# Expert rows gathered as 1 KB quarters and turned into columns by VectorE's block transpose; gate and up weights laid eight rows to a partition

**Trace summary.** One profiled execution on the slowest core, in us unless ns is written; L12 is line 12 of the kernel. 1 busy time (PEld: TensorE's weight loads), 2 busy tenths in 40 slices (PEclk: granted clock), 3 DMA queues, 4 the chain that ended last, 5 costly groups with the idle time before them and its releaser, 6 DMA issues.

```text
span 2276.2 us, 48350 instructions
## 1 busy us (share of the span) xinstructions
PE 2180.9 (96%) x20312; PEld 1797.5 (79%) x20313; DVE 749.2 (33%) x1810; ACT 366.7 (16%) x864; POOL 577.7 (25%) x828
## 2 busy tenths in 40 slices
PE   8999997998896999999999999999999999999997
PEld 5665445677565989898998989889898898998975
DVE  2234776454632172222222222222222222212224
ACT  2222653223220101010100101001010010110101
POOL 1123222222323122222222222222232222322222
PEclk9999997989997999999999999999999999999999
DMA  8000114011107788888989799998999979899897
GB/s 266 1 0 19 20 36 155 20 48 49 46 21 256 258 276 275 287 262 279 293 273 325 227 343 296 291 320 287 305 303 298 327 239 341 269 348 352 265 327 287
DMA packets 381988, 505.99 MB, mean 222 GB/s; under 512 B 19248, under 2 KB 295284, under 8 KB 381720
## 3 DMA queue, kind: packets, MB, share of 16 engines
q1 hardware_dynamic: 362632, 459.58, 60.3%
q0 software_dynamic: 19136, 43.29, 7.0%
HBM read 472.19 MB, written 33.05 MB: 222 GB/s over the span
## 4 chain that ended last, share of the span: by engine, by line
PE 75%; DVE 3%; issue 3%; POOL 1%; DMA 1%; DVEq 0%; POOLq 0%; ACT 0%; SPq 0%; ACTq 0%
PE ps L1832 40%; PE ps L1860 12%; PE ps L1845 10%; PE ps L1259 5%; PE ps L1810 2%; PE ps L1819 1%; PE ps L1110 1%; DVE arena L1371 1%; PE ps L1061 1%; PE ps L1068 1%; DVE arena L1358 1%; PE ps L1104 0%; POOL arena L1671 0%; PE ps L1217 0%; DVE arena L2048 0%
## 5 line engine op out<-in xcount | busy, mean ns | idle before, releaser
L1832 PEld LDWEIGHTS ps<-arena 128*64 128x64 f32 (+1 forms) x12544 | 962.3, 152 | 19.0 <-issue 16.6
L1832 PE MATMUL ps<-arena 128*64 128x108 f32 (+29 forms) x12544 | 974.8, 273 | 1.3 <-DVE arena L1978 0.8
L2002 DVE TENSOR_SCALAR arena<-ps,arena 128x108 f32<-128x108 f32 (+29 forms) x256 | 92.4, 361 | 1067.2 <-PE ps L1832 1063.5
L1668 POOL TENSOR_TENSOR arena<-arena 128x108 f32<-128x108 f32 (+29 forms) x256 | 133.1, 520 | 1071.6 <-DVEq L2009 1071.6
L1860 PE MATMUL ps<-arena 128*128 128x224 f32 (+14 forms) x1920 | 273.4, 303 | 0.2 <-POOL arena L1671 0.2
L1744 ACT ACTIVATE arena<-arena 128x108 f32<-128x108 f32 (+29 forms) x256 | 81.5, 318 | 1181.2 <-DVE arena L2002 1181.2
L1860 PEld LDWEIGHTS ps<-arena 128*128 128x128 f32 x1920 | 270.4, 189 | 1.0 <-POOL arena L1671 0.4
L1845 PE MATMUL ps<-arena 128*128 128x512 f32 x544 | 236.4, 592 | 0.0
L1845 PEld LDWEIGHTS ps<-arena 128*128 128x128 f32 x544 | 102.0, 190 | 122.1 <-issue 121.4
L550 PE MATMUL ps<-arena 128*128 128x384 f32 (+1 forms) x512 | 171.8, 495 | 2.4 <-DMA arena<-in_w_in 2.4
L550 PEld LDWEIGHTS ps<-arena 128*128 128x128 f32 x512 | 97.6, 193 | 68.6 <-DVE arena L653 2.7
(11 more groups left out here) (283 smaller groups left out, 1526.1 us busy)
## 6 DMA issues: line engine op xcount, KB each, us to landing
arena<-in_exp_w_gu SPq DMA_DIRECT2D x256, 1024.0 KB, 10.0
arena<-in_exp_w_down SPq DMA_DIRECT2D x64, 2048.0 KB, 11.3
arena<-in_exp_b_down SPq DMA_DIRECT2D x17, 512.0 KB, 10.1
arena<-in_x SPq DMA_DIRECT2D x16, 512.0 KB, 9.0
arena<-in_w_in SPq DMA_DIRECT2D x8, 1024.0 KB, 9.7
h_dram<-arena SPq DMA_DIRECT2D x16, 512.0 KB, 2.9
arena<-in_w_out SPq DMA_DIRECT2D x1, 4096.0 KB, 14.2
arena<-h_dram SPq DMA_DIRECT2D x8, 512.0 KB, 13.5
```

Source lines behind the costliest of these rows:

```text
L1668: v.tensor_tensor(gmn[m % 2][:, 0:n], gmn[m % 2][:, 0:n], umn[m % 2][:, 0:n], ALU.mult).then_inc(S("gum", m % 2), 1)
L1832: last = t_.matmul(bank(m % 4)[c0:c1, q * CAP:q * CAP + n], wslot[g][:, k, 256 * q + c + c0:256 * q + c + c1], xT[:, k, 0:n], start=(k == ...
L2002: v.tensor_scalar(gmn[r][:, 0:n], bank(m % 4)[:, 0:n], of[:, m:m + 1], LIMIT, ALU.add, ALU.min).then_inc(S("gmn", r), 1)
```

**Old kernel.**

| | us |
|---|---|
| median of 3 runs | 2276.16 (2275.43 to 2278.61) |
| span of the profiled execution | 2276.2 |
| TensorE matmul busy | 2180.9 (96%) |
| TensorE weight load busy | 1797.5 (79%) |
| VectorE busy | 749.2 (33%) |
| GpSimd busy | 577.7 (25%) |
| ScalarE busy | 366.7 (16%) |
| DMA queue q1, time of packets | 60.3% of 16 engines' span |
| DMA queue q0 (indirect), time of packets | 7.0% |

**Task.**

```python
def moe_ffn(h, router_w, router_b, w_gu, b_gu, w_down, b_down):
    ...
    logits = (xf @ router_w + router_b).astype(jnp.float32)
    top_val, top_idx = lax.top_k(logits, TOP_K)
    gates = jax.nn.softmax(top_val, axis=-1)
    ...
    xin = x_pad[buf_tok].reshape(n_blocks, MOE_BLOCK, d)

    def expert_block(args):
        xb, e = args
        gu = xb @ w_gu[e] + b_gu[e]
        gate, up = jnp.split(gu, 2, axis=-1)
        gate = jnp.minimum(gate, SWIGLU_LIMIT)
        up = jnp.clip(up, -SWIGLU_LIMIT, SWIGLU_LIMIT)
        return ((up + 1.0) * (gate * jax.nn.sigmoid(SWIGLU_ALPHA * gate))) @ w_down[e] + b_down[e]
    ...

def reference(x, norm_mix_g, w_in, ...):
    h = x
    for l in range(DEPTH):
        y = rmsnorm(h, norm_mix_g[l])
        ...
        mix = jnp.concatenate([out_a, out_b], axis=-1)
        h = h + mix @ w_out[l]
        h = h + moe_ffn(rmsnorm(h, norm_ffn_g[l]), router_w[l], router_b[l], exp_w_gu[l],
                        exp_b_gu[l], exp_w_down[l], exp_b_down[l])
    return rmsnorm(h, final_norm_g)
```

**Modification.** The rows of `h2_dram` now hold the gain already: GpSimd multiplies them in the mixer part, and VectorE does it for the last pair. For every expert but the first, 32 tokens are gathered per issue, each token as four 1 KB quarters, one quarter to a partition. The row numbers of the quarters are made by a product on VectorE (`spread_list`), a small matmul (`spread_lists`) and one more operation on VectorE (`quad_rows`). VectorE's 32x32 block transpose then writes `xT`. That leaves channel 8p + k on partition p of block k, so the gate and up weights are loaded in that order. The first expert, and the rare extra blocks, keep the gather of whole rows and the transpose on TensorE. The final gain is loaded into the same buffer later.

```diff
+CHUNKS = tuple(-(-w // 32) for w in ROWS)
...
+        xin_rows = xin.rearrange("p j (c k) -> p j k c", k=KT)
+        xin_quads = xin.rearrange("p j (s n) -> p (j s) n", s=4)
+        h2_quads = h2_dram.rearrange("t (q n) -> (t q) n", q=4)
...
-        gu_v = exp_w_gu[0].rearrange("e (k p) (g n) -> e p k g n", p=P, g=2)
+        gu_v = exp_w_gu[0].rearrange("e (p k) (g n) -> e p k g n", p=P, g=2)
...
-            sp.dma_start(fin_g[:], final_norm_g.partition_broadcast(P)).then_inc(p, 16)
+            sp.dma_start(gain_row[:], norm_ffn_g[0].partition_broadcast(P)).then_inc(p, 16)
...
+            def h_gain(i, s):
+                pool.wait_ge(S("h2_scaled", s), i + 1)
+                rows = mixT[s].rearrange("p a b -> p (a b)")
+                v.tensor_tensor(rows, rows, gain_row[:], ALU.mult).then_inc(S("h2_ready", s), 1)
...
+                    for s in range(2):
+                        h_gain(i - 1, s)
...
+            for s in range(2):
+                pool.wait_ge(S("h2_out", s), 16 * PAIRS)
...
                 a.activation(mixT[s].rearrange("p a b -> p (a b)"), xh[s], ACT.Copy, scale=small[:, 28 + s:29 + s]
-                             ).then_inc(S("h2_ready", s), 1)
+                             ).then_inc(S("h2_scaled", s), 1)
...
+            def last_rows_normed(i, s):
+                dve.wait_ge(S("h_rs", s), i + 1)
+                v.scalar_tensor_tensor(mixT[s].rearrange("p a b -> p (a b)"), xh[s], small[:, 28 + s:29 + s], gain_row[:],
+                                       ALU.mult, ALU.mult).then_inc(S("h2_ready", s), 1)
...
             rows_of(i, 0)
+            last_rows_normed(i, 0)
             residual(i, 1, range(1, 2))
...
             v.tensor_copy(tab[:, T_MAIN:T_MAIN + NE], bank(7)[:, 0:NE]).then_inc(S("planned"), 1)
+            last_rows_normed(i, 1)
             dve.wait_ge(S("planned"), 1)
+            dve.wait_ge(S("h2_ready", 1), PAIRS)
...
-            def gather_main(r):
-                pool.wait_ge(S("idx_in", r % 4), 16 * (r // 4 + (r % 4 > 0)))
-                gather(idx[r], TILES[r])
+            def gather_chunk(r, c):
+                pool.indirect_dma_start(xin_quads[:, c, :], None, h2_quads,
+                                        bass.IndirectOffsetOnAxis(ap=quad_at[r % 2][:, c:c + 1], axis=0)).then_inc(S("chunks"), 16)
...
+            def gather_ahead(r, m):
+                if r >= NE:
+                    return
+                if m == 0:
+                    pool.wait_ge(S("xin_free"), r)
+                    if r > 1:
+                        pool.wait_ge(S("chunks"), 16 * chunks_to(r))
+                    pool.wait_ge(S("quad_at"), r)
+                for c in ((0, 1) if m == 0 else (m + 1,)):
+                    if c < CHUNKS[r]:
+                        gather_chunk(r, c)
+
             for r in range(NE):
-                if r + 1 < NE:
-                    pool.wait_ge(S("xin_free"), r + 1)
-                    pool.wait_ge(S("xin", 0), 16 * r + 16)
-                    pool.wait_ge(S("xin", 1), 16 * wide_to(r + 1))
-                    gather_main(r + 1)
-                    if r + 3 < NE:
-                        load_main(r + 3)
+                if r + 3 < NE:
+                    load_main(r + 3)
                 if r == LAST:
                     pool.wait_ge(S("y_out"), 16 * tiles_to(r - 1))
                     scatter(idx[r - 1], r - 1, ROWS[r - 1], y_home(r - 1))
-                gated(r, ROWS[r], lambda m: scatter_main(r - 1, m))
+                gated(r, ROWS[r], lambda m: scatter_main(r - 1, m), lambda m: gather_ahead(r + 1, m))
...
-            def rows_in(b, before, wide, tiles):
-
-                for j in range(tiles):
-                    pe.wait_ge(S("xin", j), 16 * (wide if j else b) + 16)
+            def rows_in(b, before):
+
+                for j in range(2):
+                    pe.wait_ge(S("xin", j), 8 * before + 16)
                     for r in range(2):
                         if j == 1:
                             pe.wait_ge(S("gu_bank", r), 2 * b + 1)
                         for k in range(4):
                             last = t_.transpose(bank(4 * (1 - j) + r)[:, k * P:(k + 1) * P],
-                                                xin[:, j, (4 * r + k) * P:(4 * r + k + 1) * P], ident)
+                                                xin_rows[:, j, 4 * r + k, :], ident)
                         last.then_inc(S("xT_ps", r), 1)
...
+            def spread_lists(r):
+                for e in ((1, 2) if r == 0 else (r + 2,)):
+                    if e < NE:
+                        pe.wait_ge(S("spread"), e)
+                        t_.matmul(bank(4)[:, 8 * (e % 2):8 * (e % 2) + 8], same_row, spread[e % 2], start=True, stop=True
+                                  ).then_inc(S("spread_ps"), 1)
+
+            def between_main(r, m):
+                if m == 0:
+                    spread_lists(r)
+                rows_out_main(r - 1, m)
+
+            rows_in(0, 0)
             for r in range(NE):
-                pe.wait_ge(S("xT_sb"), 2 * tiles_to(r + 1))
-                gate_up(r, ROWS[r], lambda m: rows_out_main(r - 1, m))
-                if r + 1 < NE:
-                    rows_in(r + 1, tiles_to(r + 1), wide_to(r + 1), TILES[r + 1])
+                if r == 0:
+                    pe.wait_ge(S("xT_sb"), 4)
+                else:
+                    pe.wait_ge(S("xT_in"), r)
+                gate_up(r, ROWS[r], lambda m: between_main(r, m))
                 if TILES[r] == 2:
                     down(r, ROWS[r], tiles_to(r), wide_to(r))
                 else:
@@ -1883,8 +1933,8 @@
 
             pe.wait_ge(S("more_ready"), 1)
...
-            def rows_in(before, tiles):
-
-                for j in range(tiles):
+            def rows_in(before):
+
+                for j in range(2):
                     for r in range(2):
                         dve.wait_ge(S("xT_ps", r), before + (j + 1))
-                        v.tensor_tensor(xT[:, 4 * r:4 * r + 4, j * P:(j + 1) * P], heads(bank(4 * (1 - j) + r)),
-                                        over_cols(ffng_T[:, 4 * r:4 * r + 4]), ALU.mult).then_inc(S("xT_sb"), 1)
+                        v.tensor_copy(xT[:, 4 * r:4 * r + 4, j * P:(j + 1) * P], heads(bank(4 * (1 - j) + r))).then_inc(S("xT_sb"), 1)
                 dve.sem_inc(S("xin_free"), 1)
+
+            def quads_in(r):
+                dve.wait_ge(S("chunks"), 16 * chunks_to(r + 1))
+                v.transpose(xT.rearrange("p k (c n) -> p k c n", n=32)[:, :, 0:CHUNKS[r], :],
+                            xin_quads.rearrange("p c (n k) -> p k c n", k=KT)[:, :, 0:CHUNKS[r], :]).then_inc(S("xT_in"), 1)
+                dve.wait_ge(S("xT_in"), r)
+                dve.sem_inc(S("xin_free"), 1)
+
+            def spread_list(e):
+                dve.wait_ge(S("idx_in", e % 4), 16 * (e // 4 + (e % 4 > 0)))
+                v.tensor_tensor(spread[e % 2].rearrange("p (j c) -> p j c", j=2), idx[e][:, :, 0:1].broadcast_to([P, 2, 4]),
+                                own_chunk.rearrange("p (j c) -> p j c", j=2), ALU.mult).then_inc(S("spread"), 1)
+
+            def quad_rows(e):
+                dve.wait_ge(S("spread_ps"), e)
+                v.tensor_scalar(quad_at[e % 2], bank(4)[:, 8 * (e % 2):8 * (e % 2) + 8], 4.0, quadrant, ALU.mult, ALU.add
+                                ).then_inc(S("quad_at"), 1)
...
-            rows_in(0, TILES[0])
+            def prepared(r):
+                return tuple(e for e in ((1, 2) if r == 0 else (r + 2,)) if e < NE)
+
+            def between_main(r, m):
+                if m == 1:
+                    for e in prepared(r):
+                        quad_rows(e)
+                if r < LAST:
+                    rows_out_main(r - 1, m)
+
+            rows_in(0)
             for r in range(NE):
                 biases(main_expert(dve, r), eb[r % 2])
+                for e in prepared(r):
+                    spread_list(e)
                 if r == LAST:
                     rows_out_narrow(r - 1)
-                clamps(r, ROWS[r], eb[r % 2], (lambda m: rows_out_main(r - 1, m)) if r < LAST else lambda m: None)
+                clamps(r, ROWS[r], eb[r % 2], lambda m: between_main(r, m))
                 if r + 1 < NE:
-                    rows_in(tiles_to(r + 1), TILES[r + 1])
+                    quads_in(r + 1)
                 if r == 1:
                     plan_more()
                 if r < LAST:
@@ -2068,6 +2146,7 @@
                 dve.wait_ge(S("yt_ps", q), TALL)
                 v.scalar_tensor_tensor(yt[:, 1, half], bank(6 + q), gate, hg[:, half], ALU.mult, ALU.add).then_inc(S("last_h"), 1)
...
+    c[:, C_SEL:C_SEL + P] = row % 32 == col % 32
+    c[:, C_OWN:C_OWN + 8] = row // 32 == col[:, 0:8] % 4
+    c[:, C_QUAD] = i // 32
...
```

More of the change, by code:

```diff
@@ L47 @@
 C_ID, C_TRI, C_ONE, C_DIAG, C_LV = 0, 128, 256, 384, 512
-C_IOTA = C_LV + (LEVELS - 1) * 128
+C_SEL = C_LV + (LEVELS - 1) * 128
+C_OWN, C_QUAD = C_SEL + 128, C_SEL + 136
+C_IOTA = C_QUAD + 1
 C_WIDTH = C_IOTA + NE
@@ L85, in program @@
```

(45 more changed lines are left out.)

**Estimate beforehand.** TensorE was taken to bound the experts. From 2276.2 us, 45 off for transposes, plus 7 for small matmuls, 6 for down-projection waits and 3 for the mixers and last pair gave 2247 us, range 2230 to 2274 us.

**After the run.** Run time stayed within half a per cent, up by 0.34%.

The changed kernel takes 2284.6 us (median of 6 runs, 2277.34 to 2289.71), the kernel before 2276.57 us beside it (2275.43 to 2279.0). The ratio is 1.0034, 95% interval 1.0019 to 1.0049: slower by 8 us, where 29 us less were forecast. The profiled execution is the longest of the six, with a span of 2288.1 us, 11.9 us over the span before.

A forecast was written before the change was run, and what follows sets the result against it.

The forecast's parts named there:

- The transposes: On TensorE in the experts: tiles shrink from 47 to 2, 1.0 us each, so 45 us go.
- The waits of the down projections: Wide experts' down projections wait for the last block of hT: 0.4 us for each of 15, 6 us added.
- The small matmuls' own length: On TensorE in the experts: 31 small matmuls of two instructions, 0.22 us a pair, together 7 us added.
- The gain in the mixers: Gain multiplied in the mixers, together with the later rows of the last pair: may cost 3 us.
- The DMA: Expert weights: 1 KB gathers and new row order take 4% off the rate, TensorE waits, about 2300 us; slower had 0.16.

**Why the prediction was wrong.**

**The step that failed: the small matmuls stood in the sum with their own length, 7 us, and with no wait for the product of VectorE that they read.** The forecast was 2247 us, from 45 us of transposes taken off TensorE, 7 us of small matmuls, 6 us of waits in wide down projections and 3 us at the mixers; the kernel took 2284.6 us, ratio 1.0034 (1.0019 to 1.0049). The main cause is one wait. The small matmul that spreads the list of expert 4 stands in TensorE's order behind the first step of expert 2 and needs a product of VectorE, which VectorE makes only after a plan of 30 us. TensorE stood still for 17.3 us, then ran 4.5 us at the granted clock 0.50, and gate and up of expert 2 took 64.2 us in place of 44.0. With that one product put ahead of the plan the kernel took 2265.45 us, ratio 0.9957 (0.9943 to 0.9971), 19 us less than the changed kernel. VectorE's total is a third of the span, but its longest unbroken work comes once, and just there. In the kernel before, the plan ran at the same place, from 816.78 to 846.93 us, and TensorE did not wait for it, since its first four steps needed nothing of VectorE; so no wait there gave a sign, only VectorE's own timeline did. The granted clock was 0.50, that is 1.2 GHz, for the 4.5 us after the stop and 0.99 in the next 8. The Trainium skill, page "TensorE: Matmul & The Clock Gate", section "What's actually happening", says that an idle TensorE drops to 1.2 GHz and comes back to 2.4 GHz when busy; the trace agrees.

Without this wait the gain would still have been 11 us and not 29, for the sizes of other terms were off, as follows.

**The transposes: right, a little too large.** 360 transposes were to give back 45 us; the stretches between gate and up and the down projection shrank by 41.7 us in all. A tile was priced by its busy time of 1.0 us, but on the timeline of the kernel before eight transposes start 0.88 us ahead of the down projection.

**The waits of the down projections: right mechanism, half the size.** The transposes had covered the making of the last block of hT. 0.4 us for each wide expert was forecast, 6 us; the waits are 9.6 us over 15 experts, and the wide down projections are 12.2 us longer, the narrow ones 1.6. The chain was read at the third step of gate and up, 2.40 us, and not at the last; that one took 2.41 us, so this changed nothing. The estimate took the chain from VectorE's start and left out the 0.32 us by which the down projection starts before it. With the small matmul moved into the gap that the transposes left, the waits fell from 9.6 to 6.4 us and the expert stretch by 4.5 us, of which 2.1 us come from the small matmuls costing less there.

**The small matmuls' own length: somewhat too small.** 7 us were forecast, 0.22 us a pair; the 62 instructions are busy 10.6 us, 0.34 us a pair, and gate and up, without expert 2, is 10.3 us longer.

**The gain in the mixers: not seen.** 3 us were set down. With the product for expert 4 put ahead of the plan, the kernel took 2266.39 us without GpSimd's multiplication in the mixers and 2265.45 with it. The start of the experts scatters from 710.4 to 718.7 us over three profiles with the same code ahead of them, and the 5.4 us in the profile of the changed kernel lie within that; a cost of 3 us could hide there. The scatter goes with the granted clock, 0.95 from 500 to 600 us in the earliest and 0.90 in the latest.

**The DMA: the rival was real, but paid elsewhere and less.** It was to make TensorE wait for weights and end at 2300 us. TensorE waited for no weights among the experts in either kernel. But the new order of weight rows alone, in the kernel before (whose weights then meet the wrong channels), cost 5 us (ratio 1.0024, 1.0015 to 1.0034). A part of that shows at the end: from the last down matmul to the end it is 14.9 and 14.6 us with the old order and 16.8 to 19.0 us with the new one, as the final loads stand in the same queue behind the last weights. Where the rest of the 5 us lies was not shown, and in the changed kernel the intervals with the new and the old order overlap (0.9943 to 0.9971 and 0.9932 to 0.9966). The mean 1 KB packet took 51.0 and 51.3 ns in the two profiles with the old order and 51.8 to 52.3 ns in the five with the new one. The new order moved the rows that two neighbouring partitions read from 8 to 64 KB apart, and the pieces of one partition from 1 MB to 8 KB apart. The Trainium skill, page "DMA: Bandwidth & Descriptors", section "Latency and other measured facts", has copies slow down as the pitch between the rows that the partitions read grows to large powers of two, from 207 GB/s at 512 KiB to 103 GB/s at 4 MiB. Slower packets at the larger pitch have the same direction, but no run here tried the pitch by itself, and the cause was not shown. The smaller gathers were not tried by themselves either.

**What is left of the gain.** In the profile of the kernel with the product ahead of the plan, from the first gate and up matmul to the last down matmul it is 1531.0 us against 1548.0 before: 41.7 us less for transposes, and 13.8 us in the down projections, 9.2 us in gate and up and 1.7 us at expert 2 given back. The end gives back another 2.9 us, and the experts start 2.9 us earlier, which is scatter. So this profile, the fastest of five, shows 17 us; by the medians the gain is 11 us.

**Open.** Why the granted clock in the mixers, and with it the experts' start, differs between executions; why the 1 KB packets are slower in the new order, and where the cost of that order lies apart from the end.

**What to carry to other kernels.**

When TensorE gets an instruction that needs another engine, look for the longest unbroken work in that engine's order, not at its share of the span: work that runs once can stop TensorE for as long as it lasts, and the clock charges for it again (here 4.5 us at half clock after 17.3 us). Before work is taken from a bound engine, ask what that work covers, such as the last step of a chain beside it. Where loads stand in one queue, slower weights that no matmul waits for can still delay the loads behind them; here the end came 2 to 4 us later after the last down matmul.

**What the runs showed of the hardware.**

- VectorE's block transpose of fp32 took 2.04 us for 1024 elements per partition and 3.44 us for 1792, while a product of 1024 elements took 1.23 us. The Trainium skill, page "Vector Engine (DVE) Microarchitecture Reference", section "3.8 The reshape front-end and per-opcode configuration", has the transpose keep up one element per cycle and lane; this one is 1.7 times as long as the product of that size, and the measurement decides. From 1024 to 1792 elements it took 1.8 ns for each more. Its input is read with a stride of 8 elements. The same instruction on 128 consecutive fp32 elements, in the mixers, took 0.31 us, where the strided sizes would lead to 0.41 us (an estimate), so the stride is a likelier reason than fp32. It was not tried by itself.
- Gathering a quarter of the tokens per issue costs GpSimd as much for each issue: 0.996 us in the mean for the 145 gathers of 128 quarters (32 tokens) against 0.992 us for a gather of 128 whole rows.
